# Loads of the opening reordered, part of a product and late sums on VectorE sooner, expert diagonals on ScalarE

## The diff under test

It has three parts. In the opening, SyncE asks for the weights of chunk 0 after four of the six tiles of x, for the Fourier tables last, and GpSimd asks for the broadcast tables of the late chunks only after three early products. The second half of the last early chunk is summed on VectorE and brought in by matmuls with a picking column; VectorE no longer waits for the last early product ahead of the late sums, and the spreads, output products, routing of unit 0 and late sums 14 and 15 stand in another order. In the expert layers, ScalarE takes the Gelu, multiplies by the gate and writes the diagonals; VectorE does neither and doesn't wait for the Gelu.

```diff
--- before.py
+++ after.py
@@ -135,6 +135,7 @@
 ...
     rz_at = pers[:, 80:84]
+    pick = pers[:, 96:100]
 
@@ -390,6 +391,10 @@
 ...
 
+    def f_part(s):
+
+        return at(F_JUNK_AT + 512 * s, 512)
+
     def f_ab(g):
@@ -398,24 +403,34 @@
 ...
     def fourier_sp(sp):
+        xt = x.rearrange("(t p) d -> p t d", p=P)
+        wm = w_mod[0].rearrange("(k p) n -> p k n", p=P)
+
+        def tiles_in(pair):
+            sp.dma_start(X[:, 2 * pair:2 * pair + 2, :], xt[:, 2 * pair:2 * pair + 2, :]).then_inc(sem(f"x_in{pair}"), 16)
+
+        def weights_in(ch):
+            sp.dma_start(f_weights(ch), wm[:, :, ch * 512:(ch + 1) * 512]).then_inc(sem(f"m0_w{ch}"), 16)
+
         sp.dma_start(c_in, cc).then_inc(sem("c_in"), 16)
-        xt = x.rearrange("(t p) d -> p t d", p=P)
-        for pair in range(NT // 2):
-            sp.dma_start(X[:, 2 * pair:2 * pair + 2, :], xt[:, 2 * pair:2 * pair + 2, :]).then_inc(sem(f"x_in{pair}"), 16)
+        tiles_in(0)
+        tiles_in(1)
+        weights_in(0)
         sp.dma_start(f_ident, ident).then_inc(sem("e0_tables"), 16)
 ...
         sp.dma_start(f_cols, cols0).then_inc(sem("f_cols_in"), 16)
-        wm = w_mod[0].rearrange("(k p) n -> p k n", p=P)
-        for ch in range(EARLY):
-            sp.dma_start(f_weights(ch), wm[:, :, ch * 512:(ch + 1) * 512]).then_inc(sem(f"m0_w{ch}"), 16)
-            if ch == 0:
-                sp.dma_start(at(F_DFT_L_AT, 1536), dft_l).then_inc(sem("dft_in"), 16)
-                sp.dma_start(at(F_DFT_C_AT, 512), dft_c).then_inc(sem("dft_in"), 16)
-                sp.dma_start(at(F_DFT_G_AT, 256), dft_g).then_inc(sem("dft_in"), 16)
+        weights_in(1)
+        tiles_in(2)
+        weights_in(2)
+        weights_in(3)
+        sp.dma_start(at(F_DFT_L_AT, 1536), dft_l).then_inc(sem("dft_in"), 16)
+        sp.dma_start(at(F_DFT_C_AT, 512), dft_c).then_inc(sem("dft_in"), 16)
+        sp.dma_start(at(F_DFT_G_AT, 256), dft_g).then_inc(sem("dft_in"), 16)
         late_load(sp, 0, 0, 2 * LATE)
 ...
         four = four_w.rearrange("(k p) n -> p k n", p=P)
+        pool.wait_ge(sem("m0_product"), EARLY - 1)
         late_tables(pool, 0)
@@ -468,6 +483,10 @@
 ...
         nc.vector.memset(late_ones(0), 1.0)
+        nc.vector.memset(pick, 0.0)
+        dve.drain()
+        nc.vector.memset(pick[:, 0:1], 1.0)
+        nc.vector.memset(pick[:, 3:4], 1.0)
         for lo, hi in ((0, LT), (LT, NT)):
@@ -493,6 +512,17 @@
 ...
 
+        dve.wait_ge(sem(f"m0_w{EARLY - 1}"), 16)
+        for k in range(KD // 2, KD):
+            for s in range(2):
+                a, w, c = f_part(s), f_weights(EARLY - 1)[:, k, :], silu_c[:, k, s:s + 1]
+                if k == KD // 2:
+                    last = nc.vector.tensor_scalar(a, w, c, None, ALU.mult)
+                else:
+                    last = nc.vector.scalar_tensor_tensor(out=a, in0=w, scalar=c, in1=a, op0=ALU.mult, op1=ALU.add)
+            if k < KD - 1:
+                dve.drain()
+        last.then_inc(sem("m0_part"), 1)
         dve.wait_ge(sem("f_cols_in"), 16)
@@ -507,7 +537,6 @@
 ...
         dve.drain().then_inc(sem("f_coef"), 1)
-        dve.wait_ge(sem("m0_product"), EARLY)
         for j in range(LATE - 2):
@@ -530,9 +559,10 @@
 ...
             wait(pe, "m0_row", ch - 1)
-            for k in range(KD):
+            end = KD // 2 if ch == EARLY - 1 else KD
+            for k in range(end):
                 last = nc.tensor.matmul(bank(6 + ch % 2)[0:2, :], silu_c[:, k, :], f_weights(ch)[:, k, :],
-                                        start=(k == 0), stop=(k == KD - 1))
+                                        start=(k == 0), stop=(k == end - 1))
             last.then_inc(sem("m0_product"), 1)
@@ -540,7 +570,13 @@
 ...
                 last = nc.tensor.matmul(f_cols_ps[:, o:o + 2], f_row(ch)[:, b * P:(b + 1) * P], f_ident[0:2, 0:2],
-                                        start=True, stop=True)
+                                        start=True, stop=(ch < EARLY - 1))
+                if ch == EARLY - 1:
+                    if b == 0:
+                        pe.wait_ge(sem("m0_part"), 1)
+                    for s in range(2):
+                        last = nc.tensor.matmul(f_cols_ps[:, o:o + 2], f_part(s)[:, b * P:(b + 1) * P],
+                                                pick[:, 2 * s:2 * s + 2], start=False, stop=(s == 1))
             if ch == EARLY - 1:
@@ -575,11 +611,11 @@
 ...
         columns(1)
-        pe.wait_ge(sem("dft_in"), 48)
-        pe.wait_ge(sem("f_norm"), 1)
         product(3)
 ...
         columns(3)
+        pe.wait_ge(sem("dft_in"), 48)
+        pe.wait_ge(sem("f_norm"), 1)
         token_transform(0)
@@ -1132,7 +1168,7 @@
 ...
             dve.drain()
-            nc.vector.tensor_scalar(gate_sb[:, r % AHEAD_UNITS, :], expo, rtotal, None, ALU.mult)
+            nc.vector.tensor_scalar(gate_sb[:, r % AHEAD_UNITS, :], expo, rtotal, None, ALU.mult).then_inc(S("gates"), 1)
             dve.drain()
@@ -1205,7 +1241,17 @@
 ...
                 nc.scalar.activation(act_out[:, b * BATCH:(b + 1) * BATCH], dots[:, b * BATCH:(b + 1) * BATCH],
-                                     ACT.Gelu).then_inc(S("gelu"), 1)
+                                     ACT.Gelu)
+                act.drain()
+                if b == 0:
+                    W(act, "gates", u + 1)
+                for j in range(b * BATCH, (b + 1) * BATCH):
+                    nc.scalar.activation(act_out[:, j:j + 1], act_out[:, j:j + 1], ACT.Copy,
+                                         scale=gate_sb[:, u % AHEAD_UNITS, j:j + 1])
+                act.drain()
+                for j in range(b * BATCH, (b + 1) * BATCH):
+                    nc.scalar.activation(diag[:, (u * TOPK + j) % SLOTS, :], pid, ACT.Copy, scale=act_out[:, j:j + 1]
+                                         ).then_inc(S("diag"), 1)
                 if u + 2 < units:
@@ -1246,11 +1292,6 @@
 ...
                         last_keys(dve, u + 2)
-                W(dve, "gelu", u * BATCHES + b + 1)
-                for j in range(b * BATCH, (b + 1) * BATCH):
-                    nc.vector.tensor_scalar(diag[:, (u * TOPK + j) % SLOTS, :], pid, act_out[:, j:j + 1],
-                                            gate_sb[:, u % AHEAD_UNITS, j:j + 1], ALU.mult, ALU.mult
-                                            ).then_inc(S("diag"), 1)
 
@@ -1308,24 +1349,24 @@
 ...
                     fourier_pe(pe)
+                    late_spread(pe, 0, 3)
                     fourier_out(pe, 0)
-                    late_spread(pe, 0, 3)
                     late_spread(pe, 0, 4)
+                    late_spread(pe, 0, 5)
                     fourier_out(pe, 1)
-                    late_spread(pe, 0, 5)
+                    turn_h(pe, 0)
                     fourier_out(pe, 2)
-                    turn_h(pe, 0)
-                    fourier_out(pe, 3)
                     q_product(pe, 0)
                     q_turn(pe, 0)
-                    late_spread(pe, 0, 6)
                     W(pe, "keys", 16)
                     key_product(pe, 0)
-                    fourier_out(pe, 4)
+                    fourier_out(pe, 3)
+                    late_spread(pe, 0, 6)
                     q_product(pe, 1)
                     q_turn(pe, 1)
+                    key_product(pe, 1)
+                    fourier_out(pe, 4)
                     late_spread(pe, 0, 7)
-                    key_product(pe, 1)
                     fourier_out(pe, 5)
@@ -1353,12 +1394,12 @@
 ...
                     fourier_finish(dve, 1)
+                    fourier_finish(dve, 2)
+                    route_first(dve, 0)
+                    fourier_finish(dve, 3)
+                    late_out(dve, 0, 6)
                     late_sum(dve, 0, 14)
                     late_sum(dve, 0, 15)
-                    fourier_finish(dve, 2)
-                    late_out(dve, 0, 6)
-                    fourier_finish(dve, 3)
-                    route_first(dve, 0)
                     fourier_finish(dve, 4)
```

## What the kernel has to compute

```python
for i in range(2):
    mod_l = silu(c) @ w_mod[i] + b_mod[i]          # also mod_c, from c_ctx; split in six
    hl = modulate(rmsnorm(xl, norm_g[i, 0]), sh1_l, sc1_l)   # and hc
    # layer 0: fft2 over (tokens, 128 channels of a group), real part, @ four_w_out
    # layer 1: differential attention with axial rotary positions
    xl = xl + ga1_l * yl                            # and xc
    # PEER: 8 heads, two lots of 128 keys, top 16 of each, top 16 of the 256 sums
    s = einsum('thcd,hcnd->thcn', (h @ w_q).reshape(T, 8, 2, 128), keys)
    gate = softmax(best)                            # of the 16 best sums
    act = gelu(einsum('tkd,td->tk', u[expert], h))
    out = einsum('tk,tkd->td', gate * act, v[expert])
    xl = xl + ga2_l * out
return rmsnorm(xl, final_g)
```

## Baseline

| what | value |
|---|---|
| time, median of 3 runs | 4128.29 us (4126.45 to 4131.9) |
| profiled execution: its time, its span | 4134.95 us, 4133.4 us |
| TensorE busy, of the span | 83% |
| VectorE busy | 74% (3059.7 us) |
| ScalarE busy | 15% (618.7 us) |
| GpSimd busy | 35% |
| gathers of experts, median time from issue to landing | 1280, 12.3 us |
| HBM traffic over the span | 350 GB/s |

### Its profile

The page is one execution under the profiler, slowest core; times in us unless marked ns, Lnnn a source line. Parts: engine busy times, 40 slices in busy tenths (PEclk is TensorE's granted clock), DMA queues, the critical chain, the costliest instruction groups (busy, mean ns, idle before and its releaser), DMA issues. The chain is left out here.

```text
span 4133.4 us, 30822 instructions
## 1 busy us (share of the span) xinstructions
PE 3450.9 (83%) x8880; PEld 1623.5 (39%) x8880; DVE 3059.7 (74%) x7504; ACT 618.7 (15%) x1527; POOL 1459.1 (35%) x1325
## 2 busy tenths in 40 slices
PE   6878888888888888888886998887888888888886
PEld 3433434443434343443432444433434343343432
DVE  3768888887878878787876544727878878888876
ACT  2101111111111111111111103601111111111111
POOL 0024444444444444444441000004444444444443
PEclk9999999999999999999998998989999999999999
DMA  7479999999999999999996431019999999999997
GB/s 280 144 282 419 413 413 408 412 414 409 408 413 407 417 411 416 407 412 409 411 420 272 159 111 42 1 54 401 408 420 415 413 408 411 417 406 419 409 413 327
DMA packets 230305, 1449.86 MB, mean 351 GB/s; under 512 B 22772, under 2 KB 31606, under 8 KB 66038
## 3 DMA queue, kind: packets, MB, share of 16 engines
q0 software_dynamic: 194064, 1380.01, 81.6%
q1 hardware_dynamic: 36072, 67.89, 4.6%
HBM read 1445.71 MB, written 2.10 MB: 350 GB/s over the span
## 5 line engine op out<-in xcount | busy, mean ns | idle before, releaser
L1184 PE MATMUL ps<-arena 128*128 128x512 f32 x5120 | 2432.2, 626 | 554.4 <-DVE arena L1251 554.0
L1274 POOL DMA_INDIRECT arena<-experts,arena x1280 | 1430.2, 1117 | 1967.7 <-PE ps L1184 1746.6
L1226 DVE CUSTOM_DVE_ANT_0 arena<-arena 128x1024 f32<-128x1024 f32 x1280 | 1557.6, 1223 | 512.7 <-DMA arena<-experts,arena 510.8
L1184 PEld LDWEIGHTS ps<-arena 128*128 128x128 f32 x5120 | 981.7, 198 | 1857.1 <-issue 1074.7
L1207 ACT ACTIVATE arena<-arena 128x2 f32<-128x2 f32 x640 | 130.1, 203 | 2797.7 <-DVE arena L1226 2797.7
L1251 DVE TENSOR_SCALAR arena<-arena 128x128 f32<-128x128 f32 x1280 | 388.3, 356 | 33.0 <-ACT arena L1207 25.0
L1023 PE MATMUL ps<-arena 128*128 128x256 f32 x1280 | 292.3, 382 | 2.8 <-DMA arena<-peer_wq 2.8
L1023 PEld LDWEIGHTS ps<-arena 128*128 128x128 f32 x1280 | 245.2, 192 | 71.4 <-issue 41.7
L668 PE MATMUL ps<-arena 128*128 128x512 f32 x512 | 225.2, 596 | 3.1 <-DMA arena<-diff_w_in 3.1
L1265 POOL DMA_DIRECT2D arena<-peer_wq x8 | 7.0, 886 | 403.7 <-POOLq L785 350.6
L668 PEld LDWEIGHTS ps<-arena 128*128 128x128 f32 x512 | 96.8, 191 | 119.5 <-issue 119.5
(11 more groups left out here) (166 smaller groups left out, 1964.7 us busy)
## 6 DMA issues: line engine op xcount, KB each, us to landing
arena<-experts,arena POOLq DMA_INDIRECT x1280, 12.3
arena<-w_mod SPq DMA_DIRECT2D x8, 2048.0 KB, 18.7
arena<-w_mod SPq DMA_DIRECT2D x16, 1024.0 KB, 5.2
arena<-w_mod POOLq DMA_DIRECT2D x16, 1024.0 KB, 5.5
arena<-diff_w_in SPq DMA_DIRECT2D x6, 2048.0 KB, 9.2
arena<-peer_wq POOLq DMA_DIRECT2D x8, 1024.0 KB, 12.3
arena<-peer_wq SPq DMA_DIRECT2D x8, 1024.0 KB, 17.4
arena<-b_mod POOLq DMA_DIRECT2D x12, 512.0 KB, 15.2
```

The lines of the kernel that those rows point to most:

```text
L1184: last = nc.tensor.matmul(acc(t)[:, half * 512:(half + 1) * 512], diag[:, n % SLOTS, :], ring[:, n % SLOTS, D + half * 512:D + (half + 1) ...
L1226: last = nc.vector.tensor_tensor_reduce(out=u_row, in0=u_row, in1=h_of(t), scale=1.0, scalar=0.0, op0=ALU.mult, op1=ALU.add, accum_out=dot ...
L1274: nc.gpsimd.indirect_dma_start(out=ring[:, n % SLOTS, :], out_offset=None, in_=experts, in_offset=bass.IndirectOffsetOnAxis(ap=idx_sb[:, u ...
```

## Expected

The prediction took DMA to bound the expert layers (share 1.00 at 411 GB/s) and a dependent chain the opening; 4128 less 24 us (opening) and 22 us (diagonals) gave 4082 us, range 4046 to 4110.

## Timing with the edit

New time over old: 0.9953, so close to no change.

The changed kernel takes 4107.11 us (median of 5 runs, 4104.76 to 4111.44) against 4126.45 us before (5 runs on the same chip). The ratio is 0.9953, with a 95% interval from 0.9938 to 0.9967: 19.3 us, or 0.47%, faster.

What follows compares the result with a forecast made beforehand.

Steps and rivals of the forecast that it cites:

- the 46 us named: Whole kernel: 24 us from the opening and 22 us from the diagonals in the expert layers, taken off 4128 us.
- The new order of spreads and sums: Opening, TensorE: the reordered calls take some of TensorE's waits from the rest of the chain, about 7 us gained.
- The more even feed of DMA by the diagonals on ScalarE: Expert layers: diagonals no longer stand behind routing pieces on VectorE, so the DMA queue is fed more evenly, 22 us gained.
- the head of the opening: Opening up to the Fourier transforms: first weights land near 13 us, transforms start near 46 instead of 63.05, 17 us gained.
- the 70 us: Expert layers: most a dip-free feed could gain, all 1280 gathers needing about 3265 us at 411 GB/s and 3195 at 420.
- The longer ScalarE sequence: Expert layers: two scalings and two diagonals in sequence, 203 ns or a little more each, roughly half a microsecond more.
- The strongest way to the other side: Expert layers: slots held 0.6 us longer in a 20.4 us ring cost 95 us, about 4200 us; slower by over 0.2%: 0.04.

## Looking back

### Why the prediction missed

The forecast was 4082 us with a range from 4046 to 4110; the kernel took 4107.11, inside the range and on the side forecast, but of the 46 us named only 19.3 came. The main cause of the measured gain is two shorter stretches that add up: the opening, by which the first gather of expert rows is issued 10.9 us sooner (234.53 instead of 245.39 us) and which alone gives 8.5 us, and the diagonals on ScalarE (the 128x128 matrices of gate times activation by which TensorE multiplies each gathered row), which alone give 10.7 us.

Two terms of the sum failed. The new order of spreads and sums, counted as 7 us gained, lost 4.75 us at the first gather. The more even feed of DMA by the diagonals on ScalarE, counted as 22 us, was worth 10.7. Together they are 23 of the 27 us missing; 1.6 us more are missing at the head of the opening, and 2.4 us lie between the 10.9 us at the first gather and the 8.5 us of time, within the interval of that run (4 to 12 us).

**The head of the opening: right.** The prediction had the first weights land near 13 us and the transforms start near 46, 17 us sooner. They landed at 14.41 us, and the transforms started at 47.60 instead of 63.05, 15.4 us sooner. By the timelines the order of the loads did all but 0.2 us of it: the first product starts 15.26 us sooner (29.67 less 14.41). Splitting the last chunk of the modulation product between TensorE and VectorE earned nothing by them; it was not taken back by itself. TensorE takes 3.60 us for its half instead of 7.03, but from the end of that product to the transforms it now needs 5.4 us for the columns (42.24 to 47.60), where it needed 1.8 (61.26 to 63.05).

**The new order of spreads and sums: the wrong way round.** The prediction counted 7 us for waits that it would take out of TensorE's chain. The order put one in. Spread 5, the matmuls that bring VectorE's sum of late chunk 5 to all partitions, was moved ahead of output product 1, the second of the six tiles of the Fourier stage's output. There TensorE stood still for 12.13 us until that sum was done, with the product's own operands ready. With that spread behind product 1 and the turning of h behind product 2, as before the change, and all else changed, the product started at 132.56 instead of 148.29 us, the first gather came 6.9 us sooner, and the kernel took 4097.72 us. With the whole order of before and all else changed, it took 4099.44 us and the first gather came 15.6 us sooner than before the change. So the order cost 4.75 us where 7 were expected: 11.75 us of the miss. The error was to weigh the order by the idle time that TensorE had before, without asking of each moved call when its own input would be ready. Each half of a late sum takes VectorE 5.3 to 6 us, and the sum of chunk 5 ended at 144.6 us, 12 us after product 1 could have started.

**Late sums begun at once: nothing.** The change also took away VectorE's wait for the last early product ahead of the late sums. It was never the last to end. Ahead of it VectorE waits for the last columns, which themselves follow the last early product; before the change the first late sum began at 64.09 us, right behind the Fourier coefficients. The sums begin sooner now (48.63 us) because the columns do. They then wait 6.86 us for the next weights, where they waited 4.60 before. This is read from the timelines alone.

**The diagonals: right that DMA bounds, half in size.** The prediction said that DMA bounds the expert layers, that work taken off VectorE would not be seen as such, and that a more even feed might bring 22 of 70 us. With gathers of 4 KB instead of 8 KB for each token and slot, all instructions kept, the kernel took 3405.19 us, 702 less, and this shows the bound. (That kernel leaves out the expert output in substance.) The part was worth 10.7 us: the rate rose from 411 to 413 GB/s between 600 and 1800 us, and did not come near the 420 of the best stretch. A ring slot is handed back 0.7 us sooner after its dot product (2.77 + 3.59 us from the dot to the end of the matmuls before, 2.55 + 3.11 after), and a landed row waits 0.2 us less for VectorE (0.36 to 0.15). In return the gather takes 0.8 us longer to land (12.10 to 12.89): it waits in DMA instead of on VectorE.

The step that failed is the 70 us, of which the 22 were about a third. The prediction took the 420 GB/s of the stretch from 340 to 400 us for what DMA moves when the feed has no dips. But from 300 to 400 us the kernel before, the changed one and those with only one part of the change all move 419 or 420 GB/s, while each has 411 to 414 at the mean from 600 to 1800. The DMA packets differ between the two stretches. From 300 to 400 us a packet of 8 KB took 315 ns at the mean, and about 1 in 1000 took over 340 ns, in the kernel before and in the changed one. From 600 to 1800 us the mean was 318.7 ns before and 317.9 after, with 2.4% and 1.6% over 340 ns, some over 2 us. That is over half of what is missing to 420 GB/s in both kernels. The changed kernel had at least three gathers in flight at every moment of this stretch (issued and not landed), and yet in 52 of its 480 windows of 2.5 us it moved less than 400 GB/s. A steadier feed can't be counted on to bring that back; why these packets are slow stays open.

**The longer ScalarE sequence: not felt.** The strongest way to the other side priced 0.6 us more for each slot at 95 us. At the mean the way from the dot to the diagonal did not get longer at all (2.55 us, 2.77 before); only in the batches of a unit where little routing had stood between did it (from 1.8 to 2.4 us), by somewhat more than the half microsecond that the prediction named. With the diagonals written twice on ScalarE, 0.83 us more than in the changed kernel, the kernel took 4110.83 us, 3.7 us more. The costs of the single steps were counted too low: a scaling took 287 ns and a diagonal 394, where "203 ns or a little more" was said. The Trainium skill ("ScalarE: Activation LUTs", section "What ACT_TABLE_LOAD costs") gives 186 ns plus 0.833 ns for each element, and about 93 ns more for each operand that is a pointer to one value per partition. By that, with the scale read from SBUF, an estimate from the page is 280 ns for one column and 386 for 128 columns; the trace agrees, with 287 and 394.

**What the diagonals' 10.7 us are made of: open.** It is not a shorter mean hold of the slot. With the diagonals written twice the delay from the dot to the diagonal was 3.38 us, longer than the 2.77 of before, the time from the landing of a row to the end of its matmuls was 7.85 us against 7.94, and about 7 of the 10.7 us were kept. Three things differ from before both in the changed kernel and in that one, and no run varied them by themselves:

- The handing back is more even. Before, the routing pieces stood between dots and diagonal, and the mean delay of the eight batches of a unit went from 1.8 to 3.7 us; after, from 2.3 to 2.7; with the doubled writing, from 3.0 to 3.9. The time from landing to the end of the matmuls had a standard deviation of 1.4 us before, 0.8 after and 0.9 with the doubled writing. TensorE's idle gaps of over 2 us in 2300 us of the expert layers (600 to 1800 and 2900 to 4000 us) fell from 81 to 17, and were 19 with the doubled writing.
- Fewer packets are slow. Between 600 and 1800 us 2.4% of the 8 KB packets took over 340 ns before, and 2.2% with the opening changed alone; it was 1.6% in the changed kernel, 1.4% with the diagonals changed alone and 1.5% with them written twice. The mean packet is 0.25% shorter in the changed kernel than before, where the rate rose by 0.5%.
- VectorE is less busy, and a landed row waits 0.2 us less for it.

An even feed fits all runs, but so does each of the others.

### What to carry to other kernels

Where DMA bounds a stretch at a share of 1.00, time taken off an engine comes back as time to landing: read both in the trace, and expect little of the work removed (here 0.1 us of turn for 0.9 us less of hold). Before the rate of a best stretch is taken for a ceiling that a better feed would reach, compare how long single packets take in that stretch and in the others. When calls are reordered on an in-order engine, ask of each moved one when its own input is ready and what stands behind it; a call that waits takes all behind it along, and a saving ahead of it is lost there. Look also whether a wait that is taken out was the last one to end.

### What was not expected of the hardware

TensorE's granted clock in the expert layers went with the diagonals: 0.96 from 600 to 1800 us in the kernel before and with the opening changed alone, 0.99 in the changed kernel, with the diagonals changed alone and with them written twice. The latter two windows:

```profile
600.00:1800.00 1200.00, 993.64 (x2566) 466.09 (x2564) 849.98 (x2059) 443.14 (x1381) 526.18 (x474) 0.99 1.01 414
```
```profile
600.00:1800.00 1200.00, 991.47 (x2577) 466.85 (x2577) 854.49 (x2068) 606.54 (x1852) 552.60 (x472) 0.99 1.01 414
```

So less of the time was spent at the lower of the two levels, 1.2 instead of 2.4 GHz: 106 of these 1200 us before, 24 in the changed kernel. TensorE's work is the same; what went ahead of it is that its long idle gaps were fewer (15 to 19 over 2 us in these three kernels, 79 and 81 in the two others). A matmul of 128x512 took 609 ns at the mean instead of 629. With four such matmuls for each slot that is 0.08 us of the hold, and since a hold 0.8 us longer left the turn of the ring as it was, the clock's own share in the 10.7 us is probably small; no run isolates it.

With half the bytes for each row, DMA moved 264 GB/s at a share of 0.80 from 600 to 1400 us, where full rows moved 413 at 1.01. By these shares 4 KB rows would reach about 330 GB/s at a share of 1.00 (264 / 0.80, an estimate from this window).
